# The mixer's entry in a two-stack transformer kernel: order and engines of its first tiles

## The chip, the cores and the metric

The kernel runs on one core of a Trainium2 chip as a single launch. The metric is device time in microseconds: three runs of the kernel before took 2288.88, 2294.19 and 2297.89 us, median 2294.19.

## The reference, cut to what matters

The first stack (latent attention, a short convolution, two mixtures of experts, each over 256 tokens of width 1024) ends at about 1240 us and isn't touched. The second stack has two layers of three steps, each followed by a layer norm:

```python
for l in range(DEPTH):                                  # DEPTH = 2
    x = layer_norm(ALPHA * x + 0.5 * swiglu_ffn(x, ffn1...), ln1_g, ln1_b)
    x = layer_norm(ALPHA * x + hybrid_mixer(x, w_in, w_out, sinks, ...), ln2_g, ln2_b)
    x = layer_norm(ALPHA * x + 0.5 * swiglu_ffn(x, ffn2...), ln3_g, ln3_b)
```

`hybrid_mixer` projects x (256 x 1024) by `w_in` into qa, ka, va (window attention, 8 query heads and 2 key heads of 64, window 128, with sinks) and qr, kr, vr, gr (retention, 8 heads). Queries and keys are rotated; both outputs go through `w_out`.

## The kernel before, in words

Activations lie transposed: XT holds 8 tiles (k = 0 to 7) of 128 features by 256 tokens. Products of full precision are made of three products of a rounded type: a matrix is rounded to a high part, and its low part is the difference. For weights ScalarE rounds one unit (128 x 1024, `round_weights`, L2798) into WS and VectorE subtracts (`split_weights`, L2803). WS has four places (UNITS = 4), so unit u + 4 is rounded when TensorE has used unit u. For activations the high part is XS[:, 0, k] and the low part XS[:, 1, k].

The mixer's units are numbered in the order of use: 0 and 1 are two gate tiles, taken straight from the not yet normalised x (`raw_products`, banks 5 and 7, corrected later by `correct_raw`); 2 and on are query and key tiles (13 steps with the key tile), 14 to 17 values, and so on. The key tile `ka` has no unit: it is a plain fp32 product of XT with the weights (L2857). Each engine's order is written out by hand and runs in that order; engines meet through semaphores. `begin` and `end` (L328, L336) shut a stage: no engine goes on with the next stage's listed work before all three have ended this one, but TensorE's mixer code has no `begin`.

The layer norm ahead of the mixer is `EarlyLayerNorm(0)` (L665). GpSimd takes the mean off each tile (L833, `less_mean`). VectorE inverts the deviation (L802), splits unit 3, and makes the scaled tiles (L811), between them the low parts (L847) and the splits of units 4 and 5. ScalarE adds the bias to each scaled tile in place (L756) and copies it into XS as the high part (L843). `EarlyLayerNorm(2)` runs the same code; in its last use, at the kernel's end, it makes the eight scaled tiles without low parts between them.

In the mixer, `project(0)` is the key tile, `project(1)` to `project(4)` the four query tiles of the window attention, `turn(i)` an fp32 product (L2865) for the rotation of tile i, `rotate(i)` VectorE's part of it (the key tile's writes four halves, L3203). After `project(3)` come the scores of the first pair of heads (`scores(0)`, L2904), after step 4 the window's values (L2872). `mask_scores` (L3214) and `normalise` (L3228 to L3233) are VectorE's parts of the softmax, `exps` (L3094) is ScalarE's. `turn_probs` (L2912) are TensorE's transposes of the probabilities. For the first pair `exps` stands in ScalarE's step 4, `normalise` in VectorE's step 5 and `turn_probs` in TensorE's step 6, and each step begins with its projection, or with its evacuation of that projection into RAW (`keep_raw`, L3086).

Of the kernel before, what the change touches and what calls it, by code (L numbers as in the profile page):

```python
# [20 lines left out]
ACT = mybir.ActivationFunctionType  # L21
# [5 lines left out]
KD = D // P  # L27
# [172 lines left out]
def program(nc, xT, vec, base_c, mla_c, mix_c, w, out):  # L200
    ctx = ExitStack()
    with ctx:
# [462 lines left out]
        class EarlyLayerNorm:  # L665
# [73 lines left out]
            def act(self, L):  # L739
                load_table(L, ACT.Sqrt)  # L740
                self.act_square(L, KD - 1)
                self.act_raw(L, KD - 1)
                L.wait(self.mean, 1)
                L.inc(L.eng.activation(LN_MEAN_SQ, ps[:, 6, 0:TL], ACT.Square), self.kept)
                L.inc(L.eng.copy(LN_MEAN, ps[:, 6, 0:TL]), self.kept)
                L.wait(self.var, 1)
                L.inc(L.eng.activation(RS[:, 0, 0:TL], RS[:, 0, 0:TL], ACT.Sqrt), self.std)
                stage, later = self.next
                on = self.goes_on(L)
                if on:  # L750
                    stage.round_weights(L, UNITS - 1, later)
                    if self.raw:
                        stage.round_weights(L, UNITS, later)
                for k in range(KD):
                    L.wait(self.scaled, k + 1)
                    L.inc(L.eng.activation(XT[:, k, 0:TL], XT[:, k, 0:TL], ACT.Identity,  # L756
                                           bias=LNP[:, (2 * self.i + 1) * KD + k:(2 * self.i + 1) * KD + k + 1]), self.done)
                    if k and on:
                        stream_high(L, self.done, k - 1, self.split)
                if on:  # L760
                    stream_high(L, self.done, KD - 1, self.split)
                    if self.raw:
                        stage.round_weights(L, UNITS + 1, later)
                end(L, "act")

            def dve_first(self, L, k):

# [22 lines left out]
            def dve(self, L):  # L790
                for k in (KD - 2, KD - 1):
                    self.dve_raw(L, k)
                L.wait(self.kept, 2)
                L.wait(self.sums, 1)
                L.inc(L.eng.scalar_tensor_tensor(out=RS[:, 0, 0:TL], in0=ps[:, 7, 0:TL], scalar=LN_EPS / ALPHA ** 2, in1=LN_MEAN_SQ,
                                                 op0=ALU.add, op1=ALU.subtract), self.var)
                own = self.own_tiles(L)
                for k in own:
                    L.wait(self.kept, 3)
                    L.inc(L.eng.tensor_tensor(LN_OFF[:, k, :], LN_OFF[:, k, :], LN_MEAN, ALU.subtract))  # L800
                L.wait(self.std, 1)
                L.inc(L.eng.reciprocal(RS[:, 0, 0:TL], RS[:, 0, 0:TL]))  # L802
                L.join()
                stage, later = self.next
                on = self.goes_on(L)
                if self.raw and on:
                    stage.split_weights(L, UNITS - 1, later)
                for k in range(KD):
                    if k not in own:
                        L.wait(self.less_mean, k + 1)  # L810
                    L.inc(L.eng.scalar_tensor_tensor(out=XT[:, k, 0:TL], in0=LN_OFF[:, k, :],  # L811
                                                     scalar=LNP[:, 2 * self.i * KD + k:2 * self.i * KD + k + 1],
                                                     in1=RS[:, 0, 0:TL], op0=ALU.mult, op1=ALU.mult), self.scaled)
                    if k >= 2 and on:
                        stream_low(L, k - 2, self.split)
                    if k == 3 and on and self.raw:
                        stage.split_weights(L, UNITS, later)
                if on:
                    for k in (KD - 2, KD - 1):
                        stream_low(L, k, self.split)  # L820
                if on:
                    stage.split_weights(L, UNITS + 1, later)
                end(L, "dve")
# [1878 lines left out]
        class Mixer:  # L2702
# [2 lines left out]

            ROTATED = ([("ka", 0)] + [("qa", t) for t in range(4)] + [("qr", t) for t in range(4)] + [("kr", t) for t in range(4)])
            VALUE_STEP, GATE_STEP, STEPS = 13, 17, 19
            PAIRS = 4  # L2710

# [53 lines left out]

            def unit_of(self, i):

                return RAW_GATES + i - 1 if i else None

            def weights(self, j, width):  # L2770
                return slot(self.first + j)[:, 0:KD * width].rearrange("p (k n) -> p k n", k=KD)
# [60 lines left out]
            def pe(self, L):  # L2832
                pe = L.eng

                def products(u, out_ap, x_ready=None):

                    L.wait(self.w_split, u + 1)
                    high_part, low_part = self.parts(u)
                    for k in range(KD):
                        if x_ready:  # L2840
                            L.wait(x_ready, k + 1)
                        for weights, x in ((high_part, 0), (high_part, 1), (low_part, 0)):
                            mm = pe.matmul(out_ap, weights[:, k, :], XS[:, x, k, :], start=k == 0 and x == 0 and weights is high_part,  # L2843
                                           stop=k == KD - 1 and weights is low_part)
                    L.inc(mm, self.w_used)

                def project(i):
                    if i >= 2:
                        L.wait(self.raw, i - 1)
                    if i:  # L2850
                        products(self.unit_of(i), self.tile(i), self.x_split if i == 1 else None)
                        return
                    slot_ready(L, self.first)
                    wv = self.weights(0, 512)
                    for k in range(KD):
                        L.wait(self.x_high, k + 1)
                        mm = pe.matmul(self.tile(i), wv[:, k, 0:P], XT[:, k, 0:TL], start=k == 0, stop=k == KD - 1)  # L2857
                    L.inc(mm, self.key_tile)

# [35 lines left out]


                def scores(p):
                    L.wait(self.rotated, p + 2)
                    if p:
                        L.wait(self.p_kept, p)  # L2900
                    for cols, keys in ((slice(0, P), slice(0, P)), (slice(P, 3 * P), slice(0, TL))):
                        for j in range(2):
                            queries = slice(0, P) if cols.start == 0 else slice(P, TL)
                            mm = pe.matmul(self.pair_tile(j)[:, cols], QA[self.heads(j), p, queries], KA[self.heads(j), p // 2, keys],  # L2904
                                           start=True, stop=True)
                    L.inc(mm, self.scores)
# [24 lines left out]
                raw_products(L, self, 0, 5)  # L2931
                L.wait(lns[0].var, 1)
                raw_products(L, self, 1, 7)
                for i in range(5):
                    project(i)
                    if i:
                        turn(i - 1)
                    if i == 3:
                        scores(0)
                window_values()  # L2940
                for i in range(5, self.STEPS):
                    if i < self.VALUE_STEP:
# [129 lines left out]
            def act(self, L):  # L3072
# [3 lines left out]
                def keep_raw(i):  # L3076
# [7 lines left out]

                    scale = HD ** -0.5 if part in ("qa", "kr") else 1.0
                    L.inc(act.activation(RAW[i % 2], self.tile(i), ACT.Copy, scale=scale), self.raw)  # L3086
                    if u is not None:
                        self.round_weights(L, u + UNITS)

# [18 lines left out]
                for i in range(self.STEPS):  # L3108
# [14 lines left out]
                    if i == 5:  # L3123
# [1 line left out]
                        L.inc(act.copy(VA, ps[:, 5:7, 0:P]), self.values_kept)  # L3125
                        act.sem_inc(self.values_kept.sem, 1)
                        self.values_kept.n += 1
                    if i % 4 == 0 and 4 <= i <= 16:
                        exps(i // 4 - 1)
                    if i % 4 == 2 and i >= 6:  # L3130
                        keep_probs(i // 4 - 1)
# [55 lines left out]
            def dve(self, L):  # L3187
# [48 lines left out]
                def split_out(p):  # L3236
                    L.wait(self.y_high, p + 1)
                    L.inc(v.tensor_tensor(YS[:, p, 1, :], self.pair_out(), high(YS[:, p, 0, :]), ALU.subtract), self.y_split)

                for i in range(self.STEPS):  # L3240
                    if 1 <= i <= self.VALUE_STEP:
                        rotate(i - 1)
                    if i % 4 == 3 and i >= 7:
                        split_out(i // 4 - 1)
                    if i % 4 == 3 and i // 4 < self.PAIRS:
                        mask_scores(i // 4)
                    if i % 4 == 1 and 5 <= i <= 17:
                        normalise(i // 4 - 1)
                    if i < self.VALUE_STEP:
                        if i:  # L3250
                            self.split_weights(L, self.unit_of(i) + UNITS)
                    else:
                        self.split_weights(L, VALUE_UNIT + UNITS + i - self.VALUE_STEP)
                    if i in (2, 4):
                        t = i // 2 - 1
                        correct_raw(L, self, t, (5, 7)[t], GR[:, t, :], self.corrected)
                split_out(3)

# [307 lines left out]
```

## Time and profile before

| | |
|---|---|
| runs (median of 3) | 2294.19 us |
| profiled execution, its time | 2292.21 us |
| its span, first to last instruction | 2290.4 us |
| busy: PE / DVE / ACT / POOL | 88% / 53% / 35% / 1% |
| mean granted TensorE clock | 0.954 |
| first mixer, entry (norm's reciprocal to window values) | 1435 to 1467 us |
| second mixer, entry | 1953 to 1986 us |

Times in the trace are microseconds from the span's start. PE is TensorE, PEld its weight loads, DVE VectorE, ACT ScalarE, POOL GpSimd. A row with xN merges N instructions of one line; its second figure is the time from the start of the first to the end of the last. Neighbouring products overlap, so their pace is read from the starts of two rows. The clock is a share of 2.4 GHz.

### The profile page before, as it was taken

What the parts mean: (1) busy time and instruction counts of PE and PEld (TensorE: products, weight loads), DVE (VectorE), ACT (ScalarE), POOL (GpSimd) and SP (SyncE); (2) the same over time, 40 slices, a digit from 0 to 9 for tenths busy, and PEclk for the clock granted to TensorE, in tenths of its full rate; (3) what the DMA queues carried; (4) which work ended last, traced back from release to release, by engine and by line L of the source; (5) the groups of instructions that cost most, each with busy time, mean ns of one, the idle gap of its engine ahead of it and who ended that gap; (6) DMA issues with size and microseconds to landing.
All of it is one profiled execution on the core that took longest, in us unless ns stands there. A gap on an engine that the chain in (4) does not pass through costs nothing.

```text
span 2290.4 us, 45966 instructions
## 1 busy us (share of the span) xinstructions
PE 2009.0 (88%) x17992; PEld 1549.8 (68%) x17995; DVE 1203.6 (53%) x2457; ACT 806.9 (35%) x1582; POOL 28.2 (1%) x39
## 2 busy tenths in 40 slices
PE   7999888666769988676677999998999999998998
PEld 3567555434449955444445888887888888887887
DVE  3787322111227632111114766878667767878766
ACT  2233111000015411000003655556555655556554
POOL 0000000000000000000000000100001000100000
PEclk9999999888989999888898999999999999999999
DMA  9979899999997699999999656244556546234542
GB/s 390 373 293 366 368 431 432 432 432 431 432 423 284 247 396 431 431 432 432 431 431 362 220 161 224 85 143 137 197 152 209 184 147 218 96 133 144 197 146 63
DMA packets 273700, 660.36 MB, mean 288 GB/s; under 512 B 6432, under 2 KB 203056, under 8 KB 248496
## 3 DMA queue, kind: packets, MB, share of 16 engines
q1 hardware_dynamic: 273120, 656.73, 73.8%
q10 hardware_dynamic: 464, 2.05, 0.2%
q8 instruction: 78, 1.28, 0.2%
q14 instruction: 38, 0.31, 0.0%
HBM read 657.69 MB, written 1.06 MB: 288 GB/s over the span
## 4 chain that ended last, share of the span: by engine, by line
PE 65%; DMA 19%; DVE 8%; SPq 3%; issue 3%; ACT 2%; another core or an unknown queue 1%; DVEq 0%; ACTq 0%; PEld 0%
PE ps L2517 19%; DMA ring<-in_moe_w_up 10%; PE ps L2522 10%; PE ps L1877 8%; DMA arena<-in_moe_w_up 4%; DMA A<-in_moe_w_up 4%; PE ps L2843 4%; PE ps L1906 3%; PE ps L1859 2%; SPq L3421 1%; PE ps L1827 1%; PE ps L2302 1%; PE ps L2304 1%; PE ps L2303 1%
## 5 line engine op out<-in xcount | busy, mean ns | idle before, releaser
L2517 PE MATMUL ps<-XS,WS 128*128 128x512 f32 x1280 | 449.8, 396 | 8.1 <-DVE WS L2498 8.0
L2498 DVE TENSOR_TENSOR WS<-ring,WS 128x1024 fp32r<-128x1024 f32 (+1 forms) x272 | 323.9, 1193 | 175.8 <-ACT WS L2493 175.5
L2493 ACT CAST WS<-ring 128x1024 fp32r<-128x1024 f32 (+1 forms) x272 | 278.3, 1024 | 263.2 <-PE ps L2522 259.0
L2522 PE MATMUL ps<-XS,WS 128*128 128x256 f32 x1280 | 358.0, 280 | 0.0
L2159 DVE TENSOR_TENSOR RS<-RS,ps 64x256 f32<-64x256 f32 x70 | 29.6, 423 | 574.1 <-ACT RS L1966 574.1
L1877 PE MATMUL ps<-ring,RS 128*32 128x256 f32 x2176 | 236.7, 446 | 86.3 <-DMA ring<-in_moe_w_up 32.0
L2517 PEld LDWEIGHTS ps<-XS,WS 128*128 128x128 f32 x1280 | 240.1, 188 | 67.7 <-issue 5.8
L2522 PEld LDWEIGHTS ps<-XS,WS 128*128 128x128 f32 x1280 | 241.4, 189 | 0.0
L1877 PEld LDWEIGHTS ps<-ring,RS 128*32 128x32 f32 x2176 | 124.7, 128 | 150.4 <-issue 129.3
L2517 PE MATMUL ps<-HS,WS 128*128 128x512 f32 x616 | 216.4, 396 | 0.0
L1877 PE MATMUL ps<-arena,RS 128*32 128x256 f32 x1120 | 167.1, 465 | 48.8 <-DMA A<-in_moe_w_up 23.8
L2522 PE MATMUL ps<-HS,WS 128*128 128x256 f32 x704 | 196.8, 280 | 0.0
L1966 ACT ACTIVATE RS<-ps 64x256 f32<-64x256 f32 x70 | 26.3, 375 | 482.7 <-PE ps L1877 482.7
L1877 PEld LDWEIGHTS ps<-arena,RS 128*32 128x32 f32 x1120 | 83.3, 133 | 83.1 <-issue 72.6
L2517 PEld LDWEIGHTS ps<-HS,WS 128*128 128x128 f32 x616 | 115.6, 188 | 27.3
L2522 PEld LDWEIGHTS ps<-HS,WS 128*128 128x128 f32 x704 | 132.9, 189 | 0.1
L1877 PE MATMUL ps<-SPARE,RS 128*32 128x256 f32 x576 | 81.2, 445 | 47.8 <-DMA arena<-in_moe_w_up 21.9
L1972 ACT COPY arena<-ps 128x256 f32<-128x256 f32 x70 | 26.0, 372 | 266.8 <-PE ps L1906 266.8
L1877 PEld LDWEIGHTS ps<-SPARE,RS 128*32 128x32 f32 x576 | 45.9, 127 | 78.2 <-issue 66.7
L2165 DVE COPY arena<-ps 64x128 f32<-64x128 f32 x140 | 39.7, 284 | 105.5 <-PE ps L1893 103.3
L2843 PE MATMUL ps<-XS,WS 128*128 128x256 f32 x672 | 88.7, 289 | 0.0
L2843 PEld LDWEIGHTS ps<-XS,WS 128*128 128x128 f32 x672 | 83.8, 192 | 3.0 <-issue 2.0
(407 smaller groups left out, 3577.0 us busy)
## 6 DMA issues: line engine op xcount, KB each, us to landing
ring<-in_ffn_w_gu SPq DMA_DIRECT2D x88, 1024.0 KB, 7.3
arena<-in_moe_w_down SPq DMA_DIRECT2D x32, 2048.0 KB, 48.0
ring<-in_moe_w_up SPq DMA_DIRECT2D x32, 2048.0 KB, 46.6
ring<-in_moe_w_down SPq DMA_DIRECT2D x32, 2048.0 KB, 46.5
ring<-in_moe_w_gate SPq DMA_DIRECT2D x32, 2048.0 KB, 46.0
ring<-in_w_mod SPq DMA_DIRECT2D x23, 2048.0 KB, 12.3
ring<-in_ffn_w_down SPq DMA_DIRECT2D x32, 1408.0 KB, 6.5
SPARE<-in_moe_w_gate SPq DMA_DIRECT2D x16, 2048.0 KB, 43.7
```

What stands on the lines that cost most here:

```text
L1859: mm = pe.matmul(self.combined_tile(2 * q + i), self.YS[rows, i * P:(i + 1) * P], self.COMBINE[rows, :], start=False, stop=last and i == 1)
L1877: mm = pe.matmul(ps[self.lane_rows(q), 0, 0:HALF_FF], x, weight, start=k == 0, stop=k == KD - 1)
L1906: mm = pe.matmul(ps[self.lane_rows(q), 7, 0:D // 4], self.HB[:, c, :], down[:, c, q * (D // 4):(q + 1) * (D // 4)], start=c == 0, stop=c = ...
L1966: act.activation(self.SG[2 * CAP:P], ps[0:2 * CAP, 0, 0:HALF_FF], ACT.Silu).then_inc(self.gated.sem, 1)
L1972: act.copy(self.YS, ps[:, 7, 0:D // 4]).then_inc(self.y_kept.sem, 1)
L2159: v.tensor_tensor(self.H[0:2 * CAP], self.SG[2 * CAP:P], ps[2 * CAP:P, 0, 0:HALF_FF], ALU.mult)\
L2165: v.tensor_copy(self.HB[h * 2 * CAP:(h + 1) * 2 * CAP], turned[:, h]).then_inc(self.h_kept.sem, 1)
L2493: L.inc(L.eng.copy(self.parts(u)[0], source), self.w_high)
L2498: L.inc(L.eng.tensor_tensor(wl, self.unit(u)[1], high(wh), ALU.subtract), self.w_split)
L2517: L.eng.matmul(ps[:, bank, :].rearrange("p (j t) -> p j t", j=2), wh[:, i, :], moving[:, :, k, :], start=k == 0, stop=False)
L2522: mm = L.eng.matmul(ps[:, bank, 0:TL], wl[:, i, :], moving[:, 0, k, :], start=False, stop=k == total - 1)
L2843: mm = pe.matmul(out_ap, weights[:, k, :], XS[:, x, k, :], start=k == 0 and x == 0 and weights is high_part, stop=k == KD - 1 and weights ...
```

## The change

In `EarlyLayerNorm(0)` alone: VectorE makes all eight scaled tiles first and the eight low parts after them, straight from the scaled tile and the bias; ScalarE makes the eight high parts straight from the scaled tile with the bias, then rounds unit 4, then writes the eight XT tiles with the bias (each after its low part). The splits of units 3, 4 and 5 leave the norm: unit 3 is split first thing in VectorE's mixer stage, 4, 5 and 6 in its steps 1 to 3; unit 5 is rounded in ScalarE's step 0. In the mixer the order of tiles is qa0, qa1, ka, qa2, qa3. The first two are done in pieces: qa0 with both weight parts on the high parts of x, qa1's high weights on them, then qa0's weights on the low parts, and the rest of qa1 behind the split of unit 3. `scores(0)` moves behind step 4, `mask_scores(0)` to VectorE's step 4, `exps(0)` to ScalarE's step 5, `normalise(0)` to VectorE's step 6; `turn_probs(0)` stays in step 6.

```diff
@@ EarlyLayerNorm.act, after the square root
                 if on:
                     stage.round_weights(L, UNITS - 1, later)
-                    if self.raw:
-                        stage.round_weights(L, UNITS, later)
+                if self.i == 0:
+                    self.act_split(L)
+                    end(L, "act")
+                    return
...
+            def act_split(self, L):
+                stage, later = self.next
+                for k in range(KD):
+                    L.wait(self.scaled, k + 1)
+                    L.inc(L.eng.activation(XS[:, 0, k, :], XT[:, k, 0:TL], ACT.Identity, bias=self.bias(k)), self.split[0])
+                stage.round_weights(L, UNITS, later)
+                for k in range(KD):
+                    L.wait(self.split[1], k + 1)
+                    L.inc(L.eng.activation(XT[:, k, 0:TL], XT[:, k, 0:TL], ACT.Identity, bias=self.bias(k)), self.done)
+            def dve_split(self, L):
+                for k in range(KD):
+                    L.wait(self.less_mean, k + 1)
+                    L.inc(L.eng.scalar_tensor_tensor(out=XT[:, k, 0:TL], in0=LN_OFF[:, k, :], scalar=self.gain(k),
+                                                     in1=RS[:, 0, 0:TL], op0=ALU.mult, op1=ALU.mult), self.scaled)
+                for k in range(KD):
+                    L.wait(self.split[0], k + 1)
+                    L.inc(L.eng.scalar_tensor_tensor(out=XS[:, 1, k, :], in0=XT[:, k, 0:TL], scalar=self.bias(k),
+                                                     in1=high(XS[:, 0, k, :]), op0=ALU.add, op1=ALU.subtract), self.split[1])
@@ EarlyLayerNorm.dve, after the reciprocal
+                if self.i == 0:
+                    self.dve_split(L)
+                    end(L, "dve")
+                    return
@@ Mixer
-            ROTATED = ([("ka", 0)] + [("qa", t) for t in range(4)] + ...
+            ROTATED = ([("qa", 0), ("qa", 1), ("ka", 0), ("qa", 2), ("qa", 3)] + ...
...
-                return RAW_GATES + i - 1 if i else None
+                return None if i == 2 else RAW_GATES + i - (i > 2)
@@ Mixer.pe
+                def first_tiles():
+                    parts = [self.parts(self.unit_of(i)) for i in range(2)]
+                    for i in range(2):
+                        L.wait(self.w_high if i else self.w_split, self.unit_of(i) + 1)
+                        for k in range(KD):
+                            if i == 0:
+                                L.wait(self.x_high, k + 1)
+                            for weights in parts[i][0:2 - i]:
+                                pe.matmul(self.tile(i), weights[:, k, :], XS[:, 0, k, :], start=..., stop=False)
+                    for i in range(2):
+                        if i:
+                            L.wait(self.w_split, self.unit_of(1) + 1)
+                            for k in range(KD):
+                                pe.matmul(self.tile(1), parts[1][1][:, k, :], XS[:, 0, k, :], start=False, stop=False)
+                        for k in range(KD):
+                            if i == 0:
+                                L.wait(self.x_split, k + 1)
+                            mm = pe.matmul(self.tile(i), parts[i][0][:, k, :], XS[:, 1, k, :], start=False, stop=k == KD - 1)
+                        L.inc(mm, self.w_used)
...
-                        L.wait(self.x_high, k + 1)
+                        L.wait(lns[0].done, k + 1)
...
-                    L.wait(self.rotated, p + 2)
+                    L.wait(self.rotated, (3, 3, 4, 5)[p])
...
-                for i in range(5):
+                first_tiles()
+                turn(0)
+                for i in range(2, 5):
                     project(i)
-                    if i:
-                        turn(i - 1)
-                    if i == 3:
-                        scores(0)
+                    turn(i - 1)
+                scores(0)
                 window_values()
@@ Mixer.act
                     L.inc(act.activation(RAW[i % 2], self.tile(i), ACT.Copy, scale=scale), self.raw)
+                    if i == 0:
+                        self.round_weights(L, UNITS + 1)
...
-                    if i % 4 == 0 and 4 <= i <= 16:
+                    if i == 5:
+                        exps(0)
+                    if i % 4 == 0 and 8 <= i <= 16:
                         exps(i // 4 - 1)
@@ Mixer.dve
+                splits = ((3,), (4,), (5,), (6,), (7, 8), (9,), (10, 11), (12,))
...
-                    if i % 4 == 3 and i // 4 < self.PAIRS:
+                    if i % 4 == 3 and 0 < i // 4 < self.PAIRS:
                         mask_scores(i // 4)
-                    if i % 4 == 1 and 5 <= i <= 17:
+                    if i == 6:
+                        normalise(0)
+                    if i % 4 == 1 and 9 <= i <= 17:
                         normalise(i // 4 - 1)
...
+                    for u in splits[i] if i < len(splits) else (UNITS + RAW_GATES + i - 1,):
+                        self.split_weights(L, u)
+                    if i == 4:
+                        mask_scores(0)
+                    if i in (3, 6):
+                        t = i // 3 - 1
                         correct_raw(L, self, t, (5, 7)[t], GR[:, t, :], self.corrected)
```

## Rows read from the trace of the kernel before

**Rows 1.** The page's chain of work that ended last, by engine.
```profile
PE 65%; DMA 19%; DVE 8%; SPq 3%; issue 3%; ACT 2%; another core or an unknown queue 1%; DVEq 0%; ACTq 0%; PEld 0%
```

**Rows 2.** The chain of waits, first mixer's entry: start us, us, engine, tile, line.
```profile
1436.94 1.46 DVE WS L2803
...
1445.03 4.63 PE ps L2857 x10
```

**Rows 3.** Busy time by stretch in both mixers: us, each engine's busy time, clock, DMA.
```profile
1439.50:1442.80 3.30, 1.49 (x5) 0.60 (x4) 3.30 (x6) 2.42 (x7) 2.10 (x3) 1.00 0.02 5
...
1445.00:1449.60 4.60, 4.57 (x11) 3.40 (x12) 3.65 (x8) 3.50 (x8) 0.00 (x0) 0.50 0.00 0
...
1963.20:1968.40 5.20, 5.20 (x14) 4.05 (x15) 3.94 (x8) 3.70 (x9) 0.00 (x0) 0.50 0.00 0
...
1470.00:1510.00 40.00, 40.00 (x305) 35.50 (x303) 31.65 (x61) 20.66 (x44) 0.00 (x0) 1.00 0.46 162
```

**Rows 4.** Busy time by stretch between the first stack and the second.
```profile
1236.20:1237.90 1.70, 0.00 (x0) 0.00 (x0) 1.70 (x4) 0.96 (x3) 0.00 (x0) 1.00 1.09 386
1238.10:1244.80 6.70, 6.09 (x25) 5.84 (x26) 6.46 (x16) 6.58 (x18) 0.00 (x0) 0.50 1.09 385
```

**Rows 5.** GpSimd's timeline, first mixer's entry: start us, us, line, tiles, count.
```profile
1434.49 7.11 POOL L833 TENSOR_TENSOR A<-A,RS 128x256 f32<-128x256 f32 x8 [639.91 <-DVE RAW_LOW L640]
```

**Rows 6.** VectorE's timeline, first mixer, and the last norm's scaled tiles.
```profile
1453.51 1.77 DVE L3203 TENSOR_TENSOR arena<-arena 64x256 f32<-64x256 f32 x4
1455.32 1.23 DVE L2803 TENSOR_TENSOR WS<-ring,WS 128x1024 fp32r<-128x1024 f32 x1
...
1458.85 0.16 DVE L658 TENSOR_REDUCE SPARE<-ps 128x2 f32<-128x4 f32 x1
...
1459.56 0.42 DVE L663 TENSOR_TENSOR arena<-arena,RS 128x256 f32<-128x256 f32 x1
...
1471.80 0.16 DVE L3228 TENSOR_TENSOR arena<-arena 128x4 f32<-128x4 f32 x1
...
1472.56 0.69 DVE L3233 TENSOR_TENSOR arena<-arena 128x512 f32<-128x512 f32 x1
...
2282.55 4.70 DVE L811 SCALAR_TENSOR_TENSOR XT<-A,LNP,RS 128x256 f32<-128x256 f32 x8
```

**Rows 7.** The chain of waits, its last piece.
```profile
2285.70 2.10 ACT XT L756 x5
```

**Rows 8.** Groups by line, 1956 to 1972 us, second mixer's entry: count, busy us, mean ns.
```profile
L2798 ACT CAST WS<-ring 128x1024 fp32r<-128x1024 f32 x3 | 3.1, 1044 | 0.8 <-PE ps L652 0.8
```

**Rows 9.** TensorE's timeline, first mixer.
```profile
1452.42 0.59 PE L2865 MATMUL ps<-arena 128*128 128x256 f32 x2
...
1455.72 0.59 PE L2865 MATMUL ps<-arena 128*128 128x256 f32 x2
...
1463.81 3.73 PE L2872 MATMUL ps<-ring,XT 128*128 128x128 f32 x32
1467.30 3.12 PE L2843 MATMUL ps<-XS,WS 128*128 128x256 f32 x24
1470.26 0.59 PE L2865 MATMUL ps<-arena 128*128 128x256 f32 x2
...
1473.98 0.82 PE L2912 MATMUL ps<-BASE,arena 128*128 128x128 f32 x6
```

**Rows 10.** ScalarE's timeline, first mixer.
```profile
1464.91 1.28 ACT L3094 ACT_TABLE_LOAD   x1
1466.21 0.40 ACT L3094 ACTIVATE arena<-arena 128x128 f32<-128x128 f32 x1
...
1467.98 0.19 ACT L3096 ACTIVATE arena<-arena 128x4 f32<-128x4 f32 x1
...
1470.45 0.39 ACT L3086 ACTIVATE arena<-ps 128x256 f32<-128x256 f32 x1 [2.29 <-PE ps L2843]
...
1471.67 0.37 ACT L3125 COPY arena<-ps 128x256 f32<-128x256 f32 x1
```

More of the change, by code:

```diff
@@ L751, in act @@
                     stage.round_weights(L, UNITS - 1, later)
-                    if self.raw:
-                        stage.round_weights(L, UNITS, later)
+                if self.i == 0:
+                    self.act_split(L)
+                    end(L, "act")
+                    return
+                if on:
+                    stage.round_weights(L, UNITS, later)
                 for k in range(KD):
@@ L764, in act, with bias @@
                 end(L, "act")
+            def bias(self, k):
+                at = (2 * self.i + 1) * KD + k
+                return LNP[:, at:at + 1]
+            def act_split(self, L):
[3 more added lines that the diff above has]
+                    L.inc(L.eng.activation(XS[:, 0, k, :], XT[:, k, 0:TL], ACT.Identity, bias=self.bias(k)), self.split[0])
+                stage.round_weights(L, UNITS, later)
+                for k in range(KD):
[10 more added lines that the diff above has]
+                                                     in1=high(XS[:, 0, k, :]), op0=ALU.add, op1=ALU.subtract), self.split[1])
             def dve_first(self, L, k):
@@ L2702, in program @@
         class Mixer:
-            ROTATED = ([("ka", 0)] + [("qa", t) for t in range(4)] + [("qr", t) for t in range(4)] + [("kr", t) for t in range(4)])
+            ROTATED = ([("qa", 0), ("qa", 1), ("ka", 0), ("qa", 2), ("qa", 3)] + [("qr", t) for t in range(4)] + [("kr", t) for t in range(4)])
             VALUE_STEP, GATE_STEP, STEPS = 13, 17, 19
@@ L2833, in pe, with products @@
                 pe = L.eng
-                def products(u, out_ap, x_ready=None):
+                def products(u, out_ap):
                     L.wait(self.w_split, u + 1)
@@ L2839, in products @@
                     for k in range(KD):
-                        if x_ready:
-                            L.wait(x_ready, k + 1)
                         for weights, x in ((high_part, 0), (high_part, 1), (low_part, 0)):
@@ L2845, in products @@
                     L.inc(mm, self.w_used)
+                def first_tiles():
[6 more added lines that the diff above has]
+                            for weights in parts[i][0:2 - i]:
+                                pe.matmul(self.tile(i), weights[:, k, :], XS[:, 0, k, :], start=k == 0 and weights is parts[i][0], stop=False)
+                    for i in range(2):
[8 more added lines that the diff above has]
+                        L.inc(mm, self.w_used)
                 def project(i):
-                    if i >= 2:
-                        L.wait(self.raw, i - 1)
-                    if i:
-                        products(self.unit_of(i), self.tile(i), self.x_split if i == 1 else None)
+                    L.wait(self.raw, i - 1)
+                    if i != 2:
+                        products(self.unit_of(i), self.tile(i))
                         return
@@ L2933, in pe @@
                 raw_products(L, self, 1, 7)
-                for i in range(5):
+                first_tiles()
+                turn(0)
+                for i in range(2, 5):
                     project(i)
-                    if i:
-                        turn(i - 1)
-                    if i == 3:
-                        scores(0)
+                    turn(i - 1)
+                scores(0)
                 window_values()
@@ L3244, in dve @@
                         split_out(i // 4 - 1)
-                    if i % 4 == 3 and i // 4 < self.PAIRS:
+                    if i % 4 == 3 and 0 < i // 4 < self.PAIRS:
                         mask_scores(i // 4)
-                    if i % 4 == 1 and 5 <= i <= 17:
+                    if i == 6:
+                        normalise(0)
+                    if i % 4 == 1 and 9 <= i <= 17:
                         normalise(i // 4 - 1)
[L3249 to L3255, printed above, removed]
+                    for u in splits[i] if i < len(splits) else (UNITS + RAW_GATES + i - 1,):
[4 more added lines that the diff above has]
+                        t = i // 3 - 1
                         correct_raw(L, self, t, (5, 7)[t], GR[:, t, :], self.corrected)
```

## The prediction

> **What bounds the kernel now.** I read the chain of waits first. Two thirds of it are TensorE's own products [rows 1], so time is won only where TensorE waits, or is slow. The change sits at the entry of the two mixers, so I followed the chain there: VectorE's reciprocal, the split of unit 3 from 1436.94 [rows 2], the scaled tiles, and from 1445.03 on TensorE without a break [rows 2]. The stretches show why that entry is dear: from 1439.5 to 1442.8 TensorE is busy 1.49 of 3.30 us while VectorE is busy throughout; then the granted clock stands at 0.50 (1.2 GHz), still while TensorE works 4.57 of 4.60 us, and in the second mixer for 5.20 us of work [rows 3]. Further on TensorE is busy 40.00 of 40.00 us [rows 3]. So a delay of TensorE in the middle of the mixer goes into the end one for one, and so does a gain. The whole prize is some microseconds in each of two mixers, of 2292.
>
> **The change, part by part (first mixer, trace times).**
>
> *Scaled tiles at once.* The split of unit 3, 1.46 us [rows 2], leaves the front, so the scaled tiles start at 1436.9. They still wait for GpSimd tile by tile. The nearest row is the last norm, where eight stand in a row: 4.70 us, the first of them beside GpSimd [rows 6]. Here more of them lie beside GpSimd, which ended at 1441.6 before [rows 5], part of it stretched by the split that now goes. Bounds 4.7 and 5.3 (GpSimd's old end and the last tile); I take 5.2, so 1442.1. ScalarE's high part of the last tile follows by half a microsecond: 1442.6.
>
> *What then stands before unit 3's split.* VectorE's eight low parts run 1442.1 to 1445.3 (0.40 each, the pace of the 4.70 us row where GpSimd is done), beside ScalarE. ScalarE first rounds unit 4, 1.04 us [rows 8], and then writes eight XT tiles at 0.42 us (2.10 for five [rows 7]), 3.4 us: it ends at 1447.0. Only then is the stage shut, VectorE may begin the mixer, and its first work is the split of unit 3, 1.23 us [rows 6]. With a tenth for each hand-over TensorE gets it at 1448.4. Till then it has the first tile's pieces and a third of the second's, which end with the last low part, about 1445.5. So TensorE stands still for 2.9 us: a new wait on the path. Queued behind it on TensorE are all of tile 1's remaining products, and the key tile.
>
> *From there to the window's values.* Sixteen products at 0.12 us (24 in 2.96 [rows 9]): 1.9. A turn: 0.4, as tile and turn take 3.30 [rows 9]. The key tile, 16 fp32 records: at half clock 11 of them filled 4.57 us [rows 3], so 0.21 each at full clock, 3.4. Another turn 0.4 and tile 2.9. The key tile's turn then starts at T = 1457.4. VectorE's part behind that turn is, in the order of the changed step 3: 1.1 us to the four halves (1452.42 [rows 9] to 1453.51 [rows 6]), 1.8 for them (to 1455.32), 1.2 for a split, 1.1 for the gate's correction (1458.85 to 1459.98) [rows 6]: the window's values, which wait for that correction, start at T + 5.25 = 1462.7, half a microsecond after TensorE could. They take 3.49, the next tile 2.96 [rows 9], so the turn of step 4 starts at 1469.1 instead of 1470.26 [rows 9]: **1.15 us won**.
>
> *The first pair's softmax.* Its exponentials move from ScalarE's step 4 to step 5. There they stand behind the evacuation of step 5's projection. Measured from the start of step 4's turn: evacuation +0.2 (1470.45), copy of the values +1.4 (1471.67), +1.7 free [rows 10]. Table load to the last exponential took 3.26 us (1464.91 to 1468.17) [rows 10]: +5.0. Normalising took 1.45 (1471.80 to 1473.25) [rows 6]: +6.45, and TensorE's transposes can start at +6.5. TensorE arrives there at +3.7 (1473.98 [rows 9]), because the transposes kept their step 6; before, the exponentials lay under the window's values and no wait is seen. **2.8 us lost**, and nothing behind it has slack to give back [rows 3].
>
> ScalarE and VectorE issue as many instructions as before (eight casts become eight activations), no DMA moves, and from step 8 on the splits keep their order: nothing for these, covered by the 40 us in which TensorE alone is full.
>
> *The clock.* Per mixer TensorE now has two bare gaps, 2.9 and 2.8 us. Before, it read 1.00 for the first 3.3 us of the slack entry and 0.50 after it [rows 3]. Between the two stacks there is a gap near in size: TensorE idle through 1236.2 to 1237.9, then 0.50 for 6.7 us in which it worked 6.09 [rows 4]; that costs half, 3.0 us. So each of four gaps costs between 0 (the clock holds) and 3.0. Both entries here did fall, but those gaps held less work; I take the middle, 1.5 each. The half clock of the old entry is inside the old times already.
>
> *Sum.* (2.8 - 1.15) x 2 = 3.3 us, plus 4 x 1.5 = 6.0: **9.3 us**. Against the profiled execution, 2292.2, that is 2301.5. The median of the runs, 2294.2, lies 2.0 higher, so I forecast 2303.
>
> *A rule on the table load.* Here the load took 1.28 us and the first exponential followed 1.30 after its start [rows 10]: one price, already in the 3.26. The Trainium skill, "ScalarE: Activation LUTs", section "What ACT_TABLE_LOAD costs", adds a drain to each switch of tables, about 1.38 us, 2.66 in all. By that rule each mixer would lose 1.36 more, now that the load lies on the path: 2.7 us in all. The trace does not agree so far: between the cast before and the load, and between load and exponential, there is no such hole.
>
> **The rivals.**
>
> 1. *The clock holds through the gaps.* For it: the entry's gap has a busy stretch on both sides now, and the old entry's waiting was longer. Against: the fall in the gap of rows 4. Then 3.3 us are left: 2297.5.
> 2. *The first pair isn't late, so not slower.* If the probabilities are ready 3.7 us behind step 4's turn or sooner, the wait of 2.8 goes in both mixers (5.6), and with it the two gaps at the transposes (3.0): 2294.9, and 2291.9 if the entry's gap leaves the clock alone. For it: the mask's work is done early enough (VectorE has it by T + 11, ScalarE comes at T + 13). Against: the sum of four rows is 6.45, and all of it hangs in order on step 5's projection.
> 3. *Half clock in every gap at full price.* 3.3 + 4 x 3.0 = 15.3: 2309.5. For it: rows 4, and that the second gap comes some 25 us after the first, so both see alike conditions. Against: TensorE has solid work behind each gap, and the old entry got its clock back within 4.6 us of such work.
> 4. *The drain of that page's rule is paid.* 1.36 us more of waiting at the transposes in each mixer, 2.7 on top of the forecast: 2306. Against: 1.30 us in the row.
>
> That the change doesn't do what it says is in part of the sum: "at once" still runs at GpSimd's pace for the first tiles. If GpSimd gave tiles no sooner than before, the entry's 1.15 would go: 2.3 us, inside the forecast's own range, 2298 to 2309.
>
> **How the numbers follow.** Forecast 0.52, rival 1 0.20, rival 2 0.10, rival 3 0.15, rival 4 0.03. The range 2293 to 2309 holds rivals 1 and 4, most of rival 2 and the lower part of 3; outside are half of rival 3 and a third of rival 2, with the spread of single runs (9 us between the three). A measurement tells 0.5% from no change here, 11.5 us: 2282.7 and 2305.7. Slower by more: most of rival 3 (0.13), a fifth of the forecast (0.10), half of rival 4: 0.25. Faster by more: nothing in the sum reaches it, the best case wins 2.3 us; 0.02 for what I have not seen. Within: 0.73.
>
> **What the changed profile would show.** Right: eight scaled tiles in about 5.2 us from the reciprocal; the first tile's products well before the clock's old fall; a gap of TensorE of 2.9 us ended by the split L2803; step 4's turn about 1.2 us earlier against the reciprocal; a gap of 2.8 us ahead of the transposes, ended by VectorE's normalising; stretches at 0.50 behind the gaps. Wrong: if the transposes don't wait, the largest term falls and rival 2 holds; if the clock reads 1.00 throughout, rival 1; if the unit 3 split starts before ScalarE's eight XT writes have ended, the entry's gap is mis-sized; a difference in the first stack or in the feed-forward steps would be none of this.

## The result, and the profile after

The changed kernel took 2301.81 us (median of 20 runs, 2295.95 to 2310.94), the kernel before, timed beside it, 2292.02 (20 runs, 2285.88 to 2297.89): ratio 1.0041, 95% interval 1.003 to 1.0052. That is slower by 9.8 us where 9.3 were forecast; at 0.41% it lies within half a per cent of no change, for which the prediction gave 0.73.

The chain by engine, on the page of the changed kernel, hardly moves; it answers to [rows 1].

```profile
PE 64%; DMA 19%; DVE 9%; ACT 3%; issue 3%; SPq 2%; another core or an unknown queue 1%; DVEq 0%; ACTq 0%; PEld 0%
```

The profiled execution (2307.53 us, 5.7 above the median) reaches the first mixer's reciprocal 4.76 us later than the one of before, through unchanged code, so times within a mixer are compared from that reciprocal (before 1435.16, after 1439.92). From there to the reciprocal of the next norm the mixers took 138.41 and 138.69 us before, 141.98 and 145.96 after: +3.6 and +7.3, 10.9 us in all in this execution.

TensorE's timeline of the changed kernel, first mixer; it answers to [rows 9]. The bracket is the idle time before a row and what ended it.

```profile
1448.97 1.70 PE L2898 MATMUL ps<-XS,WS 128*128 128x256 f32 x8
1453.12 1.21 PE L2894 MATMUL ps<-XS,WS 128*128 128x256 f32 x8 [2.45 <-DVE WS L2838]
...
1467.54 3.84 PE L2925 MATMUL ps<-ring,XT 128*128 128x128 f32 x32 [0.47 <-DVE arena L663]
...
1474.08 0.59 PE L2918 MATMUL ps<-arena 128*128 128x256 f32 x2
1474.32 3.22 PE L2876 MATMUL ps<-XS,WS 128*128 128x256 f32 x24
1477.38 0.59 PE L2918 MATMUL ps<-arena 128*128 128x256 f32 x2
1480.74 0.87 PE L2965 MATMUL ps<-BASE,arena 128*128 128x128 f32 x6 [2.77 <-DVE arena L3290]
1481.37 4.62 PE L2876 MATMUL ps<-XS,WS 128*128 128x256 f32 x24
```

Three new waits are to be seen: 2.45 us for the split of unit 3, 0.47 for the gate's correction, 2.77 for the normalised probabilities. The last tile takes 4.62 us where its like took 3.22: half clock. Step 4's turn comes 34.16 us behind the reciprocal, where it was 35.10 [rows 9]: the entry wins 0.94. The transposes come at 40.82, where they were 38.82: 2.00 lost by then. The second mixer has waits of the same lengths:

```profile
1974.55 2.08 PE L2894 MATMUL ps<-XS,WS 128*128 128x256 f32 x8 [2.45 <-DVE WS L2838]
...
2004.94 1.54 PE L2965 MATMUL ps<-BASE,arena 128*128 128x128 f32 x6 [2.77 <-DVE arena L3290]
```

VectorE's timeline, same place; it answers to [rows 6].

```profile
1441.71 5.36 DVE L790 SCALAR_TENSOR_TENSOR XT<-A,LNP,RS 128x256 f32<-128x256 f32 x8
1446.99 3.25 DVE L794 SCALAR_TENSOR_TENSOR XS<-XT,LNP,XS 128x256 fp32r<-128x256 f32 x8
1451.85 1.23 DVE L2838 TENSOR_TENSOR WS<-ring,WS 128x1024 fp32r<-128x1024 f32 x1 [1.61 <-ACTq L339]
...
1479.24 0.17 DVE L3285 TENSOR_TENSOR arena<-arena 128x4 f32<-128x4 f32 x1 [0.35 <-ACT arena L3151]
...
1480.00 0.69 DVE L3290 TENSOR_TENSOR arena<-arena 128x512 f32<-128x512 f32 x1
```

VectorE stands idle for 1.61 us ahead of the very split for which TensorE waits; what ends it is ScalarE's sequencer at the stage's `end` (L339).

GpSimd's timeline (all eight tiles, then the fourth and the fifth alone), answering to [rows 5], and VectorE's second and seventh scaled tile alone:

```profile
1439.26 6.34 POOL L868 TENSOR_TENSOR A<-A,RS 128x256 f32<-128x256 f32 x8 [643.44 <-DVE RAW_LOW L640]
...
1441.35 0.74 POOL L868 TENSOR_TENSOR A<-A,RS 128x256 f32<-128x256 f32 x1
...
1442.04 0.93 POOL L868 TENSOR_TENSOR A<-A,RS 128x256 f32<-128x256 f32 x1
```

```profile
1442.29 0.96 DVE L790 SCALAR_TENSOR_TENSOR XT<-A,LNP,RS 128x256 f32<-128x256 f32 x1
...
1446.20 0.47 DVE L790 SCALAR_TENSOR_TENSOR XT<-A,LNP,RS 128x256 f32<-128x256 f32 x1
```

VectorE doesn't wait for GpSimd's results: GpSimd's fourth tile is done at 1442.09, before VectorE's second begins. But VectorE's tiles take 0.96 us while GpSimd works beside them, until 1445.60, and 0.47 behind that; GpSimd's take 0.93 from the fifth on and 0.74 before. No run changes one of the two alone, so that the one slows the other is read from these rows and not tested.

ScalarE's timeline, answering to [rows 10]:

```profile
1448.47 3.30 ACT L784 ACTIVATE XT<-XT,LNP 128x256 f32<-128x256 f32 x8
...
1474.28 0.39 ACT L3139 ACTIVATE arena<-ps 128x256 f32<-128x256 f32 x1 [7.15 <-PE ps L2876]
...
1475.89 1.28 ACT L3149 ACT_TABLE_LOAD   x1
1477.19 0.40 ACT L3149 ACTIVATE arena<-arena 128x128 f32<-128x128 f32 x1
...
1478.95 0.19 ACT L3151 ACTIVATE arena<-arena 128x4 f32<-128x4 f32 x1
```

The eight XT writes end at 1451.8, and the split starts at once. ScalarE later idles 7.15 us ahead of step 5's evacuation. The mask's result is ready 0.8 us before that evacuation starts (at 1473.45, on VectorE), but the table load and the exponentials stand behind it.

The clock, by stretch (columns as in [rows 3]): first mixer, then second.

```profile
1450.70:1453.00 2.30, 0.00 (x0) 0.00 (x0) 1.16 (x2) 2.13 (x5) 0.00 (x0) 1.00 0.01 4
1453.10:1459.00 5.90, 5.88 (x34) 5.42 (x35) 2.72 (x5) 2.43 (x4) 0.00 (x0) 1.00 0.00 0
1478.00:1480.70 2.70, 0.00 (x0) 0.00 (x0) 2.23 (x7) 2.35 (x9) 0.00 (x0) 1.00 1.08 388
1482.10:1485.40 3.30, 3.30 (x18) 3.30 (x18) 2.17 (x5) 0.35 (x1) 0.00 (x0) 0.52 0.59 209
...
1974.60:1980.30 5.70, 5.70 (x22) 5.25 (x23) 1.24 (x4) 2.34 (x4) 0.00 (x0) 0.50 0.00 0
...
2005.00:2007.70 2.70, 2.70 (x13) 2.70 (x14) 2.66 (x4) 0.80 (x1) 0.00 (x0) 0.50 1.09 386
...
2096.70:2100.00 3.30, 2.82 (x10) 2.03 (x9) 2.33 (x7) 2.06 (x7) 0.00 (x0) 0.50 0.00 0
```

In the first mixer the clock stays at 1.00 through the entry's gap and falls behind the second one. In the second mixer it falls in both: half of 5.70 and half of 2.70 us is lost. That is most of the 3.7 us by which the losses of the two mixers differ. It also stood at 0.50 in the second mixer's last piece, the last row, which took 1.4 us longer for it; the kernel before kept 1.00 there, and no edit is there.

### The profile page after: what moved, and what is told of

Its sections match the earlier page's. It is cut to its first block, busy times and chain, and to the rows that moved or that the text cites. A ratio compares the mean times of both kernels' runs of the same rounds, so it can differ in the third digit from the quotient of the medians.

```text
span 2305.7 us, 45966 instructions
## 1 busy us (share of the span) xinstructions
PE 2016.5 (87%) x17994; PEld 1554.3 (67%) x17995; DVE 1205.4 (52%) x2457; ACT 808.3 (35%) x1582; POOL 26.7 (1%) x39
## 4 chain that ended last, share of the span: by engine, by line
PE 64%; DMA 19%; DVE 9%; ACT 3%; issue 3%; SPq 2%; another core or an unknown queue 1%; DVEq 0%; ACTq 0%; PEld 0%
PE ps L2552 19%; PE ps L2557 10%; DMA ring<-in_moe_w_up 8%; PE ps L1912 8%; DMA A<-in_moe_w_up 6%; DMA arena<-in_moe_w_up 4%; PE ps L1941 3%; PE ps L2876 3%; SPq L3480 2%; PE ps L1894 2%; PE ps L1862 1%; PE ps L2337 1%; PE ps L2339 1%; PE ps L2338 1%; PE ps L2938 1%
## 5 line engine op out<-in xcount | busy, mean ns | idle before, releaser
L2557 PE MATMUL ps<-XS,WS 128*128 128x256 f32 x1280 | 359.2, 281 | 0.0
L2552 PEld LDWEIGHTS ps<-XS,WS 128*128 128x128 f32 x1280 | 240.2, 188 | 68.7 <-issue 5.8
L2557 PEld LDWEIGHTS ps<-XS,WS 128*128 128x128 f32 x1280 | 241.8, 189 | 0.0
L1912 PE MATMUL ps<-A,RS 128*32 128x256 f32 x608 | 87.6, 453 | 0.0
L555 DVE SCALAR_TENSOR_TENSOR arena<-ring,arena 128x512 f32<-128x512 f32 x112 | 84.1, 751 | 3.3
## 6 DMA issues: line engine op xcount, KB each, us to landing
ring<-in_w_mod SPq DMA_DIRECT2D x23, 2048.0 KB, 11.2
```

The lines of the kernel that those rows point to most:

```text
L555: ins = L.eng.scalar_tensor_tensor(out=acc, in0=wk, scalar=CONDS[:, k:k + 1], in1=acc, op0=ALU.mult, op1=ALU.add)
L1912: mm = pe.matmul(ps[self.lane_rows(q), 0, 0:HALF_FF], x, weight, start=k == 0, stop=k == KD - 1)
L2552: L.eng.matmul(ps[:, bank, :].rearrange("p (j t) -> p j t", j=2), wh[:, i, :], moving[:, :, k, :], start=k == 0, stop=False)
L2557: mm = L.eng.matmul(ps[:, bank, 0:TL], wl[:, i, :], moving[:, 0, k, :], start=False, stop=k == total - 1)
```

## The experiments

Ratios are to the kernel before, timed beside each (20 runs for the changed kernel, 31 for e1 to e4, 23 for e5 and e6); microseconds are the ratio's distance from 1 times 2292. "Mixers" are the two lengths from reciprocal to reciprocal in each profile.

| kernel | runs | ratio, 95% interval | us | mixers |
|---|---|---|---|---|
| before | 20 | 1 | 0 | 138.41, 138.69 |
| changed | 20 | 1.0041, 1.0030 to 1.0052 | +9.4 | 141.98, 145.96 |
| e1, softmax early | 12 | 1.0018, 1.0005 to 1.0031 | +4.1 | 140.08, 139.68 |
| e2, late alone | 8 | 1.0049, 1.0030 to 1.0067 | +11.2 | 143.19, 143.67 |
| e3, split in the norm | 12 | 1.0017, 1.0006 to 1.0028 | +3.9 | 138.76, 138.83 |
| e4, gaps filled | 12 | 1.0021, 1.0008 to 1.0033 | +4.8 | 140.47, 140.46 |
| e5, both mends | 12 | 0.9998, 0.9985 to 1.0011 | -0.5 | 136.76, 136.81 |
| e6, all | 12 | 0.9975, 0.9962 to 0.9988 | -5.7 | 135.23, 135.23 |

**e1: the first pair's softmax put back.**

```diff
-                    if i == 5:
-                        exps(0)
-                    if i % 4 == 0 and 8 <= i <= 16:
+                    if i % 4 == 0 and 4 <= i <= 16:
                         exps(i // 4 - 1)
...
-                    if i == 6:
-                        normalise(0)
-                    if i % 4 == 1 and 9 <= i <= 17:
+                    if i % 4 == 1 and 5 <= i <= 17:
                         normalise(i // 4 - 1)
+                    if i == 4:
+                        mask_scores(0)
                     for u in splits[i] if i < len(splits) else (UNITS + RAW_GATES + i - 1,):
                         self.split_weights(L, u)
-                    if i == 4:
-                        mask_scores(0)
```

> The changed kernel with the first pair's softmax put back: its mask ahead of the splits of step 4, its exponentials in ScalarE's step 4, its normalising in VectorE's step 5. My theory (the loss is the wait of 2.77 us per mixer ahead of the transposes, and the half clock behind that gap): the wait is gone, the entry's gain of 1 us and its gap of 2.45 us with the half clock behind it stay: -1 to +3 us against the kernel before, some 7 us under the changed kernel. Rival (the entry is what loses, by its own gap and the later key tile): still +6 us or more, with no wait at the transposes in the profile.

The wait ahead of the transposes is gone, but 4.1 us remain (interval 1.1 to 7.1), a microsecond over the top of what I expected. TensorE's timeline shows what I had missed:

```profile
1476.25 0.82 PE L2965 MATMUL ps<-BASE,arena 128*128 128x128 f32 x6
...
1479.78 0.59 PE L2918 MATMUL ps<-arena 128*128 128x256 f32 x2
1481.32 0.44 PE L2977 MATMUL ps<-arena 128*64 128x128 f32 x4 [0.95 <-issue]
```

The first pair's outputs (L2977) wait 0.95 us in each mixer. The row names no releaser; by the code they wait for the second gate's correction, which ended at 1481.21, and e6 bears it out. The change's description doesn't say that it moved both gates' corrections, from VectorE's steps 2 and 4 to 3 and 6, there behind the splits (two of them in step 6). In the changed kernel this wait lay under the 2.77. And ScalarE's timeline shows the table load off the path: it runs right behind the cast, ahead of the wait for the mask, and the first exponential follows 4.08 us after the load's start.

```profile
1465.58 1.28 ACT L3149 ACT_TABLE_LOAD   x1
1469.66 0.41 ACT L3149 ACTIVATE arena<-arena 128x128 f32<-128x128 f32 x1 [2.79 <-DVE arena L3279]
```

The entry's gap is unchanged, 2.45 us, and here the clock fell at it in both mixers:

```profile
1451.20:1454.50 3.30, 3.30 (x13) 2.94 (x13) 0.74 (x2) 1.32 (x2) 0.00 (x0) 0.50 0.00 0
1966.60:1969.90 3.30, 2.80 (x13) 2.80 (x14) 0.78 (x2) 1.58 (x2) 0.00 (x0) 0.50 0.00 0
```

**e2: the kernel before, with exponentials and normalising one step later, and nothing else.**

```diff
-                    if i % 4 == 0 and 4 <= i <= 16:
+                    if i == 5:
+                        exps(0)
+                    if i % 4 == 0 and 8 <= i <= 16:
                         exps(i // 4 - 1)
...
-                    if i % 4 == 1 and 5 <= i <= 17:
+                    if i == 6:
+                        normalise(0)
+                    if i % 4 == 1 and 9 <= i <= 17:
                         normalise(i // 4 - 1)
```

> The kernel before with one thing alone: the first pair's exponentials in ScalarE's step 5 and its normalising in VectorE's step 6. My theory: a wait of 2.7 to 2.8 us ahead of the transposes in each mixer, 5.5 us, and 0 to 3.4 us in all for half clock behind the two gaps: +5.5 to +9 us, ratio 1.0024 to 1.0039. Rival (these steps have slack, the loss comes with the new entry): under +2 us.

TensorE's timeline of it, first mixer, and the stretch behind the transposes:

```profile
1481.11 1.25 PE L2912 MATMUL ps<-BASE,arena 128*128 128x128 f32 x6 [2.77 <-DVE arena L3235]
1482.01 4.25 PE L2843 MATMUL ps<-XS,WS 128*128 128x256 f32 x23
```

```profile
1481.50:1484.80 3.30, 3.30 (x18) 3.30 (x17) 1.02 (x2) 0.80 (x1) 0.00 (x0) 0.50 0.87 309
```

The same 2.77 us, on the old entry: these two steps alone make the kernel as slow as the whole change did (1.0049 and 1.0041, intervals overlapping). The middle, +11.2, lies over my range, though its interval (6.9 to 15.4 us) reaches into it. In the profile each mixer's transposes paid about 1.7 us for the clock, which is the 3.4 that I had allowed at most; over that, the second mixer's last piece stood at half clock for 3.4 us and took 1.4 longer, as in the changed kernel. What the rest is stays open.

**e3: unit 3 split at the end of VectorE's part of the norm.**

```diff
@@ dve_split, behind the eight low parts
+                stage, later = self.next
+                stage.split_weights(L, UNITS - 1, later)
@@ Mixer.dve
-                splits = ((3,), (4,), (5,), ...
+                splits = ((), (4,), (5,), ...
```

> The changed kernel with unit 3 split at the end of VectorE's part of the norm, behind the low parts, and not behind the stage's close. My theory (the entry's gap is the split waiting for ScalarE's eight XT writes through the stage's close): the gap shrinks from 2.45 to about 0.9 us, the clock holds at the entry, 1.5 us a mixer won and up to 1.7 more from the clock: +3.5 to +7 us against the kernel before instead of +9.8. Rival (TensorE would wait for something else at that place, the low parts or ScalarE's begin): the gap stays over 2 us and the time at +9 to +10.

Timelines of TensorE and then of VectorE in it, and both mixers by stretch:

```profile
1448.57 1.22 PE L2896 MATMUL ps<-XS,WS 128*128 128x256 f32 x8 [0.75 <-DVE WS L2840]
```

```profile
1447.30 1.22 DVE L2840 TENSOR_TENSOR WS<-ring,WS 128x1024 fp32r<-128x1024 f32 x1
```

```profile
1436.00:1520.00 84.00, 79.25 (x585) 71.31 (x584) 67.78 (x125) 44.36 (x97) 6.33 (x8) 1.00 0.26 89
1952.00:2036.00 84.00, 79.24 (x585) 71.29 (x584) 67.59 (x125) 44.51 (x97) 6.32 (x8) 1.00 0.26 89
```

As expected: the gap falls from 2.45 to 0.75, so it was the stage's close and not the low parts. The clock stays at 1.00 in this profile even behind the transposes' gap, still 2.77 us long. So a gap of that length takes the clock sometimes, not always. This profile is of the fastest of the twelve runs, and its mixers are only 0.35 and 0.14 us longer than before; what makes up the median's +3.9 it doesn't show.

**e4: products of no use in the gaps.** Nothing is left out; TensorE is given work in both gaps.

```diff
                         if i:
+                            keep_busy(L, 2, 6)
                             L.wait(self.w_split, self.unit_of(1) + 1)
...
                 def turn_probs(p):
+                    if p == 0:
+                        L.wait(self.values_kept, 2)
+                        keep_busy(L, 3, 5)
                     L.wait(self.probs, p + 1)
```

> The changed kernel with idle fp32 products of no use in the gaps, two (1.7 us) at the entry into bank 6 and three (2.6 us) ahead of the transposes into bank 5; nothing is left out. My theory (half clock behind the gaps costs some 5 us in all): the clock stays at 1.00 through both mixers, the gaps' lengths stay, +4 to +6 us against the kernel before instead of +9.8. Rival (the clock costs next to nothing, the gaps alone make the loss): +9 to +10 us, or more if the added products delay something.

TensorE's timeline, and the stretches of the first mixer:

```profile
1451.03 1.88 PE L361 MATMUL ps<-BASE 128*128 128x512 f32 x4
1453.64 1.22 PE L2895 MATMUL ps<-XS,WS 128*128 128x256 f32 x8 [0.73 <-DVE WS L2838]
...
1478.34 2.74 PE L361 MATMUL ps<-BASE 128*128 128x512 f32 x6
1481.27 0.87 PE L2969 MATMUL ps<-BASE,arena 128*128 128x128 f32 x6 [0.19 <-DVE arena L3294]
1481.90 3.12 PE L2876 MATMUL ps<-XS,WS 128*128 128x256 f32 x24
```

```profile
1440.00:1480.00 40.00, 38.04 (x262) 33.24 (x261) 30.51 (x55) 21.02 (x44) 6.11 (x8) 1.00 0.18 65
1480.00:1520.00 40.00, 39.81 (x287) 34.12 (x286) 32.94 (x64) 18.73 (x40) 0.00 (x0) 1.00 0.35 122
```

The waits are as long as in the changed kernel (the transposes come 40.82 us behind the reciprocal in both), and nothing is won but the clock, which reads 1.00 throughout: the tile behind the transposes takes 3.12 us instead of 4.62. The mixers are 2.1 and 1.8 us longer than before, close to the 2.00 lost at the transposes in the changed kernel's first mixer, and the time is +4.8 (1.8 to 7.6) instead of +9.4. So about half of the loss was half clock: 4.6 us, by an estimate from the two intervals give or take nearly 4, since they overlap a little (1.0030 to 1.0033).

**e5: both mends**, e1's edit and e3's together.

> The changed kernel with both mends: the first pair's softmax in its old steps, and unit 3 split at the end of the norm. My theory: each mend takes its own wait (2.77 and 1.70 us per mixer) and the clock holds, the 0.95 us wait behind the gate's correction stays: a mixer 1.2 to 1.7 us shorter than before (136.7 to 137.5 us from the norm's reciprocal to the next norm's), -2 to -4 us in all. Rival (TensorE's waits only move on, each mend is given back at the next wait): a mixer as long as before, 0 us or more.

The mixers came out as expected, 136.76 and 136.81, so neither mend is given back within the mixer; the time, -0.5 us with an interval of -3.4 to +2.5, can't tell the expected -2 to -4 from none.

**e6: the gates' corrections ahead of the splits as well.**

```diff
+                    if i in (3, 6):
+                        t = i // 3 - 1
+                        correct_raw(L, self, t, (5, 7)[t], GR[:, t, :], self.corrected)
                     for u in splits[i] if i < len(splits) else (UNITS + RAW_GATES + i - 1,):
                         self.split_weights(L, u)
-                    if i in (3, 6):
-                        t = i // 3 - 1
-                        correct_raw(L, self, t, (5, 7)[t], GR[:, t, :], self.corrected)
```

> The same, and the gates' corrections of steps 3 and 6 ahead of the splits of those steps. My theory: the waits of 0.47 us ahead of the window's values and 0.95 us ahead of the first pair's outputs go too, a mixer is 2.6 to 3.1 us shorter than before, -4 to -7 us in all, ratio 0.997 to 0.998. Rival: the later splits of units 6, 10 and 11 become TensorE's next wait and nothing is won over the kernel with both mends.

TensorE's timeline, first mixer:

```profile
1450.77 1.21 PE L2896 MATMUL ps<-XS,WS 128*128 128x256 f32 x8 [0.75 <-DVE WS L2840]
...
1464.64 3.84 PE L2927 MATMUL ps<-ring,XT 128*128 128x128 f32 x32
...
1474.92 0.82 PE L2967 MATMUL ps<-BASE,arena 128*128 128x128 f32 x6
...
1478.97 0.44 PE L2979 MATMUL ps<-arena 128*64 128x128 f32 x4
```

Of the waits 0.75 us are left; values, transposes and outputs follow without one. Each mixer takes 135.23 us, 1.5 less than in e5, so the rival (the later splits as the next wait) fell. The kernel takes 2286.6 (median of 12) against 2291.89: ratio 0.9975, 0.9962 to 0.9988. This version is faster than the kernel before, and its interval lies wholly below the changed kernel's.

## Why the prediction was right

*Scaled tiles at once*: 5.2 us forecast, 5.36 measured. The price was right and its ground wasn't: the tiles don't wait for GpSimd's tile by tile, they are longer while GpSimd works, 0.96 us against 0.47. The row that gave the price, the last norm's eight tiles, has GpSimd beside its first tiles too, so the size came out all the same.

*The gap before unit 3's split*: forecast 2.9 us ended by the split behind ScalarE's XT writes; measured 2.45, ended by that split. The split stood where the sum had it (11.93 us behind the reciprocal's start, forecast 1447.1 less 1435.16); TensorE's last piece before the gap ended 0.4 us later than I had it. e3 shows the cause: with the split ahead of the stage's close the gap is 0.75.

*To the window's values*: the half microsecond of waiting for the correction is there, 0.47. Won by step 4's turn: 1.15 forecast, 0.94 measured in the first mixer. In the second the half clock took it: the values start 30.38 us behind the reciprocal, where they started 28.92 us before.

*The first pair's softmax*: 2.8 forecast, 2.77 measured in both mixers. e2 shows it alone, e1 takes it away. What I did not price is the second gate's correction, 0.95 a mixer, which lay hidden under it and came out in e1.

*The clock*: 1.5 for each of four gaps, 6.0 in all. In the profile the four cost about 0, 1.5, 2.9 and 1.4, 5.8 in all, with 1.4 more in the last piece of the second mixer, which the sum didn't have; but that execution lies 5.7 us above the median. By e4's time the clock's share is 4.6 (9.4 less 4.8). The 1.5 was the middle of a range and no row's reading, so that it fits is in part luck; which gap pays differs from run to run, which no sum from one trace tells.

*The sum*: by e4 the waits cost 4.8 us where the sum had 3.3, and the clock 4.6 where it had 6.0. The two misses offset each other, and neither is clear of e4's interval. So that 9.3 and 9.8 are so close is luck; that the loss comes from the two waits and the half clock at them is shown by e1 to e4.

*The rivals*: rival 1 (the clock holds) is nearly e4, 3.3 forecast and 4.8 measured there; it isn't what the changed kernel did. One of its grounds doesn't hold by the rows: the old entry's waiting was not longer, its three waits in the first mixer (1.51, 0.56 and 0.65 us) add up to 2.72, where the new gap was forecast at 2.9. Rival 2 (no wait at the transposes) fell by the rows above. Rival 3 asked the full price at every gap; one paid it. Rival 4, the drain of the Trainium skill's page "ScalarE: Activation LUTs" ("What ACT_TABLE_LOAD costs"), isn't seen: the copy before the load ends at 1475.88, the load starts at 1475.89 and the first exponential at 1477.19, 1.30 us again, and the measurement decides.

## What to carry to other kernels

When one step of a hand-written order moves, move its consumers by as much, or check by the rows what is late next: the scores moved by one step, the exponentials and the normalising too, the transposes did not, and 2.77 us a mixer was the price, before the clock. Work put behind a stage's close inherits the slowest engine's tail; a split of 1.2 us waited 1.6 for eight writes that it did not need. And a gap on TensorE may cost more than its length: here about half of the loss was the clock behind the gaps, and it was cheaper to take both gaps' causes away (e5, -0.5 us) than to fill the gaps (e4, +4.8).

## What the runs showed that I had not expected

A gap of 2.77 us with solid work on both sides took the clock in the changed kernel's mixers and in e2's, and left it at 1.00 in e3's two; the entry's gap of 2.45 us took it in both mixers of e1, but only in the second of the changed kernel. Unchanged code differs too: in the profiles before and after, the first feed-forward step (reciprocal to reciprocal, from 1249.88 and 1251.57 to the mixer's norm) took 185.3 and 188.4 us, the next one 189.0 and 186.4. Differences of a few microseconds in this kernel are therefore read from the mixers alone, or from many runs.
